# Attention of a two-layer hybrid decoder trunk: zero-padded full-size transposes and products against exact small tail pieces

## The chip, the cores and the metric

The kernel runs on one core of one Trainium2 chip. Its time is the device time of one execution in microseconds (us). The kernel before takes 839.63 us, the median of three runs from 839.44 to 839.78.

## What is computed

Two layers of a hybrid block run on 256 tokens with 16 meta tokens ahead of them, 272 in all, with 1024 channels. Per layer, cut to what matters:

```
h = rms_norm(r);  proj = h @ w_in           -> MLA latents, diff q/k/v, two gates
A: 8 heads of latent attention, q/k 96 wide (64 + 32 rotary), v 64 wide
B: 4 heads of differential attention: (softmax(q1 k1) - lam * softmax(q2 k2)) v,
   q/k 64 wide in each of the two maps, v 128 wide, then rms_norm per head
mix = (sigmoid(g_a) * out_a + sigmoid(g_b) * out_b) @ w_out
r = r + rms_norm(mix);  r = r + rms_norm(SwiGLU(rms_norm(r)))
```

All attention is causal, softmax is in float32, and the output is the 256 tokens without the meta tokens.

## The kernel before, in words

The activations lie transposed: channels on the 128 partitions, tokens along the free axis. Large products split each float32 operand into a high and a low part (float32r) and add three matmuls, `block()`, lines 1059 to 1061. Weights stream through a ring of eight slots; ScalarE makes the high part of each slot (line 321), VectorE the low part (line 660). SyncE issues the DMAs, GpSimd the rotary adds, the sums of squares and some memsets. The order of the work on each engine is written out by hand, with semaphores between the engines.

The attention is 12 units per layer: units 0 to 3 are the differential heads ("diff units"), units 4 to 11 the latent heads ("MLA units"). They are interleaved with the 16 weight tiles of the gate projection (eight channel chunks of three matmuls each). While gate tile i runs, unit u = i - 4 is worked on. On TensorE the order, for u above 0, is: `scores(u)`; chunks 0 and 1 of the gate tile; `pv(u - 1)` (line 1287); chunks 2 to 7; `transposes(u)` (line 1275). In the last four units `head_sums` stands ahead of chunk 5. `scores(0)` stands inside gate tile 3, and `pv(11)` inside the first tiles of the next stage ("oa").

Queries come in two chunks of 128 (tokens 16 to 143, part A, and 144 to 271, part B), keys in 128, 128 and 16. The 16 meta queries have a path of their own in layer 0 (`meta_rows`, `meta_transposes`, line 1250). `scores(u)` writes part B (272 keys) and part A (144 keys) into one bank and adds the causal mask with a third, bfloat16 matmul (line 1265) that counts the semaphore VectorE waits on. A diff unit has two such maps, on partitions 0 to 63 and 64 to 127, in two banks, and issues B, B, A, A, mask, mask. VectorE takes the negative maxima (lines 869 to 872), ScalarE the exponentials (450), VectorE scales them, and in a diff unit subtracts the second map (880 to 894). This is "the chain" of a unit: it ends in `e_t`, which `transposes(u)` reads.

`transposes(u)` makes five 128x128 transposes (line 1284). The tails of 16 keys are transposed as full blocks: `e_t` has 112 columns of zeros behind part A, and later transposes overwrite what the wide ones spill. ScalarE copies the 416 columns to SBUF (line 465), and `pv` multiplies them in three products (1299 to 1301; in layer 0 a fourth for the meta queries, 1298), each over all 128 rows. The rows of keys that do not exist are zeros, set by GpSimd's memsets (603, 612, 613) with semaphores `v_padded` and `probs_padded`. An MLA unit computes the 128 columns of a pair of heads and uses 64 of them. A float32 matmul that is not a transpose runs as two passes, so its lines show twice as many records.

`spread()` (line 1127) turns per-token factors of a norm into a row on all partitions by transposes of 128 columns, also for the 16 meta tokens. `keep_clock` issues small filler matmuls.

Of the kernel before, what the change touches and what calls it, by code (L numbers as in the profile page):

```python
# [49 lines left out]

B0, B1, A0, A1 = 0, 272, 272, 416
HEAD_SUMS = 448

E_COLS = A0 + 2 * P

T_A0, T_B0, T_A1, T_B1, T_B2 = 0, 128, 256, 272, 400
PT_COLS = 416
UNITS = DIFF_HEADS + MLA_HEADS
MAPS = 2 * DIFF_HEADS + MLA_HEADS

# [79 lines left out]
def build_trunk(nc: bass.Bass, xT, weights, gains, lam_in, consts, outT):  # L140
# [4 lines left out]
    with ctx:  # L145
# [30 lines left out]
        k_t = nc.alloc_sbuf_tensor_at("k_t", [P, MLA_HEADS, TOK], f32, offset=base + 4 * (RAW + 2 * RING) * SLOT + 3 * 4 * KC * TOK)  # L176
        lat_at = at
        (lat_hi, lat_lo), at = place(lat_at, [("lat_hi", [P, QC + KVC, TOK], f32r), ("lat_lo", [P, QC + KVC, TOK], f32r)])
        (e_t, pt, ptm), _ = place(lat_at, [("e_t", [P, 2, E_COLS], f32), ("pt", [P, 2, PT_COLS], f32), ("ptm", [P, UNITS, 16], f32)])
        assert _ <= at  # L180
        v_at = at
        (kv_t, dv_t), at = place(v_at, [("kv_t", [P, MLA_HEADS, TOK], f32), ("dv_t", [P, DIFF_HEADS, TOK], f32)])
# [53 lines left out]
        rope_in, rope_done, kr_ready = sem("rope_in"), sem("rope_done"), sem("kr_ready")  # L236
        k_copied, q_placed = sem("k_copied"), sem("q_placed")
        v_ready, v_copied = sem("v_ready"), sem("v_copied")
        v_padded, probs_padded = sem("v_padded"), sem("probs_padded")

        meta_half, meta_scores, meta_shift, meta_exp = (sem(n) for n in ("meta_half", "meta_scores", "meta_shift", "meta_exp"))
        meta_probs, meta_pt, meta_copied = sem("meta_probs"), sem("meta_pt"), sem("meta_copied")
# [67 lines left out]
        def _(act):  # L310
# [75 lines left out]
            for l in range(DEPTH):  # L386
# [45 lines left out]

                def v_evac(g):
                    act.wait_ge(v_ready, 3 * l + g + 1)
                    if g == 0:
                        act.wait_ge(v_padded, l + 1)
                    for c, (a, b) in enumerate(KEYS):
                        n = b - a
                        if g == 0:
                            act.activation(v_tok[0:n, c, 0:512], ps[4 + c][0:n, :], ACT.Copy).then_inc(v_copied, 1)  # L440
                        else:
                            act.activation(v_tok[0:n, c, 512 + 256 * (g - 1):768 + 256 * (g - 1)], ps[4 + c][0:n, 0:256], ACT.Copy).then_inc(v_copied, 1)
# [19 lines left out]
                def pt_evac(u):  # L462
                    act.wait_ge(pt_ready, UNITS * l + u + 1)
                    b = u % 2
                    act.activation(pt[:, b, :], ps[6][:, 0:PT_COLS], ACT.Copy).then_inc(pt_copied, 1)

                for i in range(16):
                    u = i - 4
                    if u < 0:
                        split(S("gate") + i + HI_AHEAD)  # L470
                        if i < 3:
                            v_evac(i)
                        elif l == 0:
                            act.wait_ge(meta_shift, 1)
                            act.activation(pm[:, 1, 0:128], pm[:, 0, 0:128], ACT.Exp, scale=MLA_SCALE)
                            act.activation(pm[:, 1, 128:256], pm[:, 0, 128:256], ACT.Exp, scale=DIFF_SCALE).then_inc(meta_exp, 1)
                        continue
                    exps(u)
                    if u >= 1:
                        hi_out(u - 1)  # L480
                    split(S("gate") + i + HI_AHEAD)
                    if u == 0 and l == 0:
                        act.wait_ge(meta_pt, 1)
                        act.wait_ge(probs_padded, 1)
                        act.activation(ptm[0:16, :, :], ps[7][0:16, 256:256 + 16 * UNITS].rearrange("p (a b) -> p a b", a=UNITS), ACT.Copy).then_inc(meta_copied, 1)
                    if u == UNITS - 1:

                        act.activation(idle_act, eps, ACT.Sqrt)
                    pt_evac(u)
                    if u == 5:  # L490

                        act.wait_ge(out_copied, UNITS * l + 4)
                        act.activation(b_t[:, :, t0:], od[:, :, t0:], ACT.Square).then_inc(od_squared, 1)
# [84 lines left out]
        def _(pool):  # L578
# [17 lines left out]
            for l in range(DEPTH):  # L596
                t0, K0 = T0(l), NORMS * l
                sum_squares(K0 + NQ, t0)
                sum_squares(K0 + NKV, 0)
                rope_add(l, 0, krope[64:96, :], b_t[64:96, 0, :])  # L600

                pool.wait_ge(rope_done, 4 * l + 1)
                pool.memset(v_tok[:, 2, :], 0.0).then_inc(v_padded, 1)
                pool.wait_ge(v_padded, l + 1)
                rope_add(l, 1, dqk[:, 0:4, t0:], rot["dq"][:, :, t0:])
                rope_add(l, 2, dqk[:, 4:8, :], rot["dk"])
                rope_add(l, 3, q_rot[:, :, t0:], rot["uq"][:, :, t0:])
                pool.wait_ge(rope_done, 4 * (l + 1))

                pool.wait_ge(pe_done, plan.tile_done[plan.tile[l, "ukv", MLA_HEADS - 1]])  # L610
                if l == 0:
                    pool.memset(ptm[:, :, :], 0.0)
                pool.memset(e_t[:, :, A1:E_COLS], 0.0).then_inc(probs_padded, 1)
                for m in range(KC):

                    pool.wait_ge(tile_free, plan.tile[l, "ob", m] + 1)
                    pool.tensor_tensor(gates[:, 8 + m, t0:], gates[:, 8 + m, t0:], gates[:, m, t0:], ALU.add).then_inc(mix_ready, 1)  # L617
                sum_squares(K0 + POST_MIX, t0)
                sum_squares(K0 + PRE_FFN, t0)

                def product(j, i=None):
                    o = 0 if i is None else RING * i
                    p = 0 if i is None else 4 * i
                    J = FC * l + j
                    pool.wait_ge(silu_done, J + 1 + p)
                    pool.wait_ge(tile_free, plan.tile[l, "gu", 0] + 2 * j + 2 + o)
                    if J >= 2:
                        pool.wait_ge(ff_lo_ready, J - 1 + p)
                    pool.tensor_tensor(pbuf[:, j % 2, t0:], sbuf_[:, j % 2, t0:], ubuf[:, j % 2, t0:], ALU.mult).then_inc(ff_prod, 1)  # L629

                product(0)
                product(1)
                with pool.Fori(0, 5) as i:
                    for j in range(2, 6):
                        product(j, i)
                sum_squares(K0 + POST_FFN, t0)
                if l < DEPTH - 1:
                    sum_squares(K0 + NORMS + PRE_MIX, 0)
# [408 lines left out]
        def _(pe):  # L1047
# [74 lines left out]

            def spread(K, bank, t0, col=0, count=True):

                for c, (a, _) in enumerate(token_chunks(t0)):

                    mm = pe.transpose(ps[bank][:, 64 + a:64 + a + P], rec[K % 2][:, col + c:col + c + 1].to_broadcast([P, P]), ident)
                if count:
                    mm.then_inc(norm_bc, 1)

# [18 lines left out]
            for l in range(DEPTH):  # L1149
# [104 lines left out]
                def scores(u):  # L1254
                    U = UNITS * l + u
                    if U:
                        pe.wait_ge(exp_ready, MAPS * l + first_map(u))
                    banks = (ps[4], ps[5]) if u < DIFF_HEADS else (ps[4 + u % 2],)
                    for bank, (q_b, k) in zip(banks, qk(u, 144, 272)):
                        pe.matmul(bank[:, B0:B1], q_b, k, start=True, stop=False)  # L1260
                    for bank, (q_a, k) in zip(banks, qk(u, 16, 144)):
                        pe.matmul(bank[:, A0:A1], q_a, k[:, 0:144], start=False, stop=False)
                    for bank in banks:
                        diagonals = bank[:, 144:432].rearrange("p (a b) -> p a b", a=2)[:, :, 0:P]
                        pe.matmul(diagonals, identb[:, :], maskb[:, None, :].to_broadcast([P, 2, P]), start=False, stop=True).then_inc(scores_ready, 1)

# [8 lines left out]
                def transposes(u):  # L1275


                    pe.wait_ge(probs_ready, UNITS * l + u + 1)
                    if u == 0:
                        pe.wait_ge(probs_padded, l + 1)  # L1280
                    e = e_t[:, 0 if u < DIFF_HEADS else u % 2, :]

                    for end, src in ((T_A1 + 16, A0 + P), (T_B2 + 16, B0 + 2 * P), (T_A0 + P, A0), (T_B0 + P, B0), (T_B1 + P, B0 + P)):
                        mm = pe.transpose(ps[6][:, end - P:end], e[:, src:src + P], ident)  # L1284
                    mm.then_inc(pt_ready, 1)

                def pv(u):
                    U = UNITS * l + u
                    pe.wait_ge(pt_copied, U + 1)
                    if U:  # L1290
                        pe.wait_ge(out_copied, U)
                    col = P * u if u < DIFF_HEADS else P * (DIFF_HEADS + (u - DIFF_HEADS) // 2)
                    v = [v_tok[:, c, col:col + P] for c in range(3)]
                    p = pt[:, u % 2, :]
                    if l == 0:

                        pe.wait_ge(meta_copied, 1)
                        pe.matmul(ps[7][:, 0:16], v[0], ptm[:, u, :], start=True, stop=True)
                    pe.matmul(ps[7][:, 16:TOK], v[0], p[:, T_A0:T_A1], start=True, stop=False)  # L1299
                    pe.matmul(ps[7][:, 128:TOK], v[1], p[:, T_A1:T_B2], start=False, stop=False)  # L1300
                    pe.matmul(ps[7][:, 256:TOK], v[2], p[:, T_B2:PT_COLS], start=False, stop=True).then_inc(pv_ready, 1)


                for i in range(16):
# [195 lines left out]
```

## Time and profile before

| | |
|---|---|
| profiled execution | 839.78 us, span 837.8 us |
| runs | 839.44, 839.63, 839.78 us |
| TensorE matmul busy | 820.7 us (98% of the span), 6711 instructions |
| VectorE busy | 611.0 us (73%), 1015 instructions |
| ScalarE busy | 460.1 us (55%), 754 instructions |
| GpSimd busy | 127.5 us (15%), 131 instructions |
| attention of layer 0 and of layer 1 | about 105 to 177 us and 523 to 591 us |

The busy time of TensorE counts the tails of matmuls that overlap, so it says that hardly any gap is left, not how well each matmul fills the array. For this kernel the useful figure is the distance between the starts of neighbouring matmuls. In a row such as `563.77 0.71 PE L1284 ... x5` five records are merged: the first begins at 563.77, the last ends 0.71 later. "PEld" is the load of the stationary operand ahead of a matmul; `128*16` after the names is rows by columns of that operand, and the shape behind it is that of the moving operand. The granted clock is 1.00 nearly everywhere.

### The profile page before, as it was taken

What the parts mean: (1) busy time and instruction counts of PE and PEld (TensorE: products, weight loads), DVE (VectorE), ACT (ScalarE), POOL (GpSimd) and SP (SyncE); (2) the same over time, 40 slices, a digit from 0 to 9 for tenths busy, and PEclk for the clock granted to TensorE, in tenths of its full rate; (3) what the DMA queues carried; (4) which work ended last, traced back from release to release, by engine and by line L of the source; (5) the groups of instructions that cost most, each with busy time, mean ns of one, the idle gap of its engine ahead of it and who ended that gap; (6) DMA issues with size and microseconds to landing.
All of it is one profiled execution on the core that took longest, in us unless ns stands there. A gap on an engine that the chain in (4) does not pass through costs nothing.

```text
span 837.8 us, 17756 instructions
## 1 busy us (share of the span) xinstructions
PE 820.7 (98%) x6711; PEld 805.3 (96%) x6711; DVE 611.0 (73%) x1015; ACT 460.1 (55%) x754; POOL 127.5 (15%) x131
## 2 busy tenths in 40 slices
PE   8999999999999999999999999999999999999995
PEld 8998999999999999999999999899999999999995
DVE  5899586569597666666668995866787877667763
ACT  6656555474565444455556556555665744545550
POOL 2112000004331111101112220000143111111010
PEclk9999999999999999999999999999999999999998
DMA  8666423225536555356653665233462665644631
GB/s 289 217 186 203 146 77 101 80 98 190 163 101 217 184 158 186 116 153 183 188 173 107 196 200 178 76 102 101 147 208 75 224 197 182 193 145 150 192 124 51
DMA packets 40554, 131.05 MB, mean 156 GB/s; under 512 B 4528, under 2 KB 5936, under 8 KB 40496
## 3 DMA queue, kind: packets, MB, share of 16 engines
q1 hardware_dynamic: 40496, 130.24, 48.8%
q8 instruction: 41, 0.67, 0.3%
q14 instruction: 17, 0.14, 0.1%
HBM read 129.18 MB, written 1.05 MB: 155 GB/s over the span
## 4 chain that ended last, share of the span: by engine, by line
PE 80%; DVE 14%; ACT 2%; issue 2%; DMA 1%; POOL 0%; SPq 0%; DVEq 0%; POOLq 0%
PE bank L1059 23%; PE bank L1061 22%; PE bank L1060 22%; DVE w_lo L660 4%; PE bank L1089 2%; PE bank L1284 2%; PE bank L1260 2%; PE bank L1108 1%; DVE h_lo L682 1%; PE bank L1299 1%; PE bank L1093 1%; DVE resid L697 1%; DVE tres L690 1%; DVE lat_lo L781 1%; ACT e_t L450 1%
## 5 line engine op out<-in xcount | busy, mean ns | idle before, releaser
L660 DVE TENSOR_TENSOR w_lo<-w_raw,w_hi 128x1024 fp32r<-128x1024 f32 x260 | 347.8, 1344 | 21.7 <-ACT w_hi L321 19.5
L1059 PE MATMUL bank<-h_hi,w_hi 128*128 128x272 f32 (+1 forms) x1232 | 358.3, 291 | 1.9 <-DVE lat L678 0.7
L1061 PE MATMUL bank<-h_hi,w_lo 128*128 128x272 f32 (+1 forms) x1232 | 352.8, 286 | 0.0
L1060 PE MATMUL bank<-h_lo,w_hi 128*128 128x272 f32 (+1 forms) x1232 | 351.8, 286 | 0.0
L321 ACT ACTIVATE w_hi<-w_raw 128x1024 fp32r<-128x1024 f32 x260 | 273.0, 1054 | 117.4 <-PE bank L1061 67.8
L1059 PEld LDWEIGHTS bank<-h_hi,w_hi 128*128 128x128 f32 x1232 | 232.6, 189 | 4.1 <-issue 2.2
L1061 PEld LDWEIGHTS bank<-h_hi,w_lo 128*128 128x128 f32 x1232 | 232.4, 189 | 0.0
L1060 PEld LDWEIGHTS bank<-h_lo,w_hi 128*128 128x128 f32 x1232 | 232.2, 188 | 0.0
L1061 PE MATMUL bank<-ff_hi,w_lo 128*128 128x272 f32 (+1 forms) x352 | 100.0, 284 | 0.0
L1059 PE MATMUL bank<-ff_hi,w_hi 128*128 128x272 f32 (+1 forms) x352 | 99.9, 284 | 0.0
L1060 PE MATMUL bank<-ff_lo,w_hi 128*128 128x272 f32 (+1 forms) x352 | 99.7, 283 | 0.0
L584 POOL TENSOR_TENSOR acc<-acc,sq 128x272 f32<-128x272 f32 (+1 forms) x54 | 52.6, 975 | 198.3 <-ACT sq L334 197.8
L629 POOL TENSOR_TENSOR pbuf<-sbuf,ubuf 128x272 f32<-128x272 f32 (+1 forms) x44 | 37.4, 849 | 210.2 <-DVE ubuf L1012 207.2
L1060 PEld LDWEIGHTS bank<-ff_lo,w_hi 128*128 128x128 f32 x352 | 66.3, 188 | 0.0
L1061 PEld LDWEIGHTS bank<-ff_hi,w_lo 128*128 128x128 f32 x352 | 66.1, 188 | 0.0
L1059 PEld LDWEIGHTS bank<-ff_hi,w_hi 128*128 128x128 f32 x352 | 66.1, 188 | 0.0
L1012 DVE TENSOR_TENSOR ubuf<-bank,rstd_h 128x272 f32<-128x272 f32 (+1 forms) x44 | 19.0, 432 | 48.2 <-PE bank L1061 48.2
L550 ACT ACTIVATE sbuf<-gbuf 128x272 f32<-128x272 f32 (+1 forms) x44 | 18.7, 425 | 54.1 <-DVE gbuf L1012 54.0
L617 POOL TENSOR_TENSOR gates<-gates 128x272 f32<-128x272 f32 (+1 forms) x16 | 15.7, 1003 | 208.9 <-DVE gates L678 208.9
L450 ACT ACTIVATE e_t<-bank,small 128x272 f32<-128x272 f32 x64 | 27.0, 431 | 31.0 <-DVE small L872 31.0
L1089 PE MATMUL bank<-h_hi,w_hi 128*128 128x272 f32 (+1 forms) x144 | 38.1, 291 | 1.5 <-DVE w_lo L714 1.1
L1089 PE MATMUL bank<-h_hi,w_lo 128*128 128x272 f32 (+1 forms) x144 | 37.2, 284 | 0.0
(195 smaller groups left out, 1101.0 us busy)
## 6 DMA issues: line engine op xcount, KB each, us to landing
w_raw<-weights SPq DMA_DIRECT2D x198, 512.0 KB, 3.8
w_raw<-weights SPq DMA_DIRECT2D x32, 384.0 KB, 3.1
w_raw<-weights SPq DMA_DIRECT2D x32, 320.0 KB, 2.8
resid<-x_t SPq DMA_DIRECT2D x4, 272.0 KB, 4.7
out_t<-resid SPq DMA_DIRECT2D x4, 256.0 KB, 2.1
cst<-consts SPq DMA_DIRECT2D x1, 544.0 KB, 5.7
y<-consts SPq DMA_DIRECT2D x1, 256.0 KB, 4.9
b_t<-lam SPq DMA_DIRECT2D x1, 256.0 KB, 5.7
```

The lines of the kernel that those rows point to most:

```text
L321: act.activation(w_hi[:, n % RING, :], w_raw[:, n % RAW, :], ACT.Copy).then_inc(hi_ready, 1)
L450: last = act.activation(e_t[:, e, a:b], ps[bank][:, a:b], ACT.Exp, bias=mx[u % 2][:, s + part:s + part + 1], scale=scale, accum_out=sm[u % ...
L550: act.activation(sbuf_[:, j % 2, t0:], gbuf[:, j % 2, t0:], ACT.Silu).then_inc(silu_done, 1)
L584: pool.tensor_tensor(acc[:, K % 2, t0:], acc[:, K % 2, t0:], sq[:, plan.sq_place[K, c], t0:], ALU.add).then_inc(sq_added, 1)
L629: pool.tensor_tensor(pbuf[:, j % 2, t0:], sbuf_[:, j % 2, t0:], ubuf[:, j % 2, t0:], ALU.mult).then_inc(ff_prod, 1)
L660: dve.tensor_tensor(w_lo[:, n % RING, :], w_raw[:, n % RAW, :], w_hi[:, n % RING, :].bitcast(f32), ALU.subtract).then_inc(lo_ready, 1)
L1012: dve.tensor_tensor(buf[:, j % 2, t0:], ps[(t + k) % BANKS][:, t0:TOK], rstd_h[:, t0:], ALU.mult).then_inc(tile_free, 1)
L1059: pe.matmul(dst, wh, hi, start=first, stop=False)
L1060: pe.matmul(dst, wh, lo, start=False, stop=False)
L1061: return pe.matmul(dst, wl, hi, start=False, stop=last)
L1089: pe.matmul(ps[t % BANKS][:, t0:TOK], w[:, n % RING, k * P:(k + 1) * P], src[k][0], start=k == 0 and q == 0, stop=False)
L1260: pe.matmul(bank[:, B0:B1], q_b, k, start=True, stop=False)
```

## The change

The zero padding and the full-size tail pieces go. `e_t` has 416 columns and `pt` 384; the tails of 16 keys get a buffer of their own, `pt_edge`, on 16 partitions. Their transposes become float32 products with a stationary operand of 128x16 (two passes each), copied by a second ScalarE instruction. `pv` reads only rows that exist: the tails are products over 16 rows, four products in place of three, and an MLA unit computes its own 64 columns, at output partition 0 or 64. The memsets and their semaphores go. `scores` of a diff unit finishes the first map with its mask before it begins the second. `spread` takes 16 rows and 16 columns for the meta tokens.

```diff
-        (e_t, pt, ptm), _ = place(lat_at, [("e_t", [P, 2, E_COLS], f32), ("pt", [P, 2, PT_COLS], f32), ("ptm", [P, UNITS, 16], f32)])
+        (e_t, pt, pt_edge, ptm), _ = place(lat_at, [("e_t", [P, 2, 416], f32), ("pt", [P, 2, 384], f32), ("pt_edge", [16, 2, 32], f32),
+                                                    ("ptm", [16, UNITS, 16], f32)])
...
-                    if g == 0:
-                        act.wait_ge(v_padded, l + 1)
...
-                    act.activation(pt[:, b, :], ps[6][:, 0:PT_COLS], ACT.Copy).then_inc(pt_copied, 1)
+                    act.activation(pt_edge[:, b, :], ps[6][0:16, 384:416], ACT.Copy)
+                    act.activation(pt[:, b, :], ps[6][:, 0:384], ACT.Copy).then_inc(pt_copied, 1)
...
-                pool.wait_ge(rope_done, 4 * l + 1)
-                pool.memset(v_tok[:, 2, :], 0.0).then_inc(v_padded, 1)
-                pool.wait_ge(v_padded, l + 1)
...
-                pool.wait_ge(pe_done, plan.tile_done[plan.tile[l, "ukv", MLA_HEADS - 1]])
-                if l == 0:
-                    pool.memset(ptm[:, :, :], 0.0)
-                pool.memset(e_t[:, :, A1:E_COLS], 0.0).then_inc(probs_padded, 1)
...
-                for c, (a, _) in enumerate(token_chunks(t0)):
-                    mm = pe.transpose(ps[bank][:, 64 + a:64 + a + P], rec[K % 2][:, col + c:col + c + 1].to_broadcast([P, P]), ident)
+                for c, (a, b) in enumerate(token_chunks(t0)):
+                    n = b - a
+                    mm = pe.transpose(ps[bank][:, 64 + a:64 + b], rec[K % 2][0:n, col + c:col + c + 1].to_broadcast([n, P]), ident[0:n, 0:n])
...
-                    banks = (ps[4], ps[5]) if u < DIFF_HEADS else (ps[4 + u % 2],)
-                    for bank, (q_b, k) in zip(banks, qk(u, 144, 272)):
+                    for m, (q_a, k) in enumerate(qk(u, 16, 144)):
+                        q_b = qk(u, 144, 272)[m][0]
+                        bank = ps[4 + m] if u < DIFF_HEADS else ps[4 + u % 2]
                         pe.matmul(bank[:, B0:B1], q_b, k, start=True, stop=False)
-                    for bank, (q_a, k) in zip(banks, qk(u, 16, 144)):
                         pe.matmul(bank[:, A0:A1], q_a, k[:, 0:144], start=False, stop=False)
-                    for bank in banks:
...
-                    for end, src in ((T_A1 + 16, A0 + P), (T_B2 + 16, B0 + 2 * P), (T_A0 + P, A0), (T_B0 + P, B0), (T_B1 + P, B0 + P)):
-                        mm = pe.transpose(ps[6][:, end - P:end], e[:, src:src + P], ident)
+                    for col, src in ((0, A0), (128, B0), (256, B0 + 128)):
+                        pe.transpose(ps[6][:, col:col + P], e[:, src:src + P], ident)
+                    for col, src in ((384, A0 + 128), (400, B0 + 256)):
+                        mm = pe.matmul(ps[6][0:16, col:col + 16], e[:, src:src + 16], ident[:, P - 16:P], start=True, stop=True)
...
-                    col = P * u if u < DIFF_HEADS else P * (DIFF_HEADS + (u - DIFF_HEADS) // 2)
-                    v = [v_tok[:, c, col:col + P] for c in range(3)]
-                    p = pt[:, u % 2, :]
+                    if u < DIFF_HEADS:
+                        o, n, col = 0, P, P * u
+                    else:
+                        h = u - DIFF_HEADS
+                        o, n, col = 64 * (h % 2), 64, 512 + 64 * h
+                    b = u % 2
                     if l == 0:
...
-                        pe.matmul(ps[7][:, 0:16], v[0], ptm[:, u, :], start=True, stop=True)
-                    pe.matmul(ps[7][:, 16:TOK], v[0], p[:, T_A0:T_A1], start=True, stop=False)
-                    pe.matmul(ps[7][:, 128:TOK], v[1], p[:, T_A1:T_B2], start=False, stop=False)
-                    pe.matmul(ps[7][:, 256:TOK], v[2], p[:, T_B2:PT_COLS], start=False, stop=True).then_inc(pv_ready, 1)
+                        pe.matmul(ps[7][o:o + n, 0:16], v_tok[0:16, 0, col:col + n], ptm[:, u, :], start=True, stop=True)
+                    pe.matmul(ps[7][o:o + n, 16:TOK], v_tok[:, 0, col:col + n], pt[:, b, 0:256], start=True, stop=False)
+                    pe.matmul(ps[7][o:o + n, 144:TOK], v_tok[:, 1, col:col + n], pt[:, b, 256:384], start=False, stop=False)
+                    pe.matmul(ps[7][o:o + n, 128:144], v_tok[0:16, 1, col:col + n], pt_edge[:, b, 0:16], start=False, stop=False)
+                    pe.matmul(ps[7][o:o + n, 256:TOK], v_tok[0:16, 2, col:col + n], pt_edge[:, b, 16:32], start=False, stop=True).then_inc(pv_ready, 1)
```

## Rows read from the trace of the kernel before

**Rows 1.** Page, chain that ended last: share of the span by engine.
```profile
PE 80%; DVE 14%; ACT 2%; issue 2%; DMA 1%; POOL 0%; SPq 0%; DVEq 0%; POOLq 0%
```
**Rows 2.** Windows: stretch, length, busy us (count) of five engines, clock, DMA, GB/s.
```profile
20.00:24.00 4.00, 4.00 (x22) 4.00 (x22) 1.82 (x4) 1.35 (x3) 0.00 (x0) 0.58 0.85 277
...
523.00:545.00 22.00, 21.24 (x170) 19.18 (x169) 19.27 (x58) 12.15 (x38) 0.00 (x0) 1.00 0.23 73
545.00:591.00 46.00, 46.00 (x366) 44.68 (x365) 28.48 (x75) 26.92 (x62) 0.00 (x0) 1.00 0.32 104
```
**Rows 3.** Timeline of PE, an MLA unit of layer 1: start us, length us, instruction.
```profile
563.77 0.71 PE L1284 MATMUL bank<-cst,e_t 128*128 128x128 f32 x5
564.31 0.62 PE L1260 MATMUL bank<-k_t,q_t 96*128 96x272 f32 x2
```
**Rows 4.** Timeline of PE, a diff unit of layer 1, transposes to gate tile.
```profile
531.34 0.76 PE L1284 MATMUL bank<-cst,e_t 128*128 128x128 f32 x5 [0.26 <-DVE e_t L894]
532.03 0.73 PE L1260 MATMUL bank<-dqk_t 64*128 64x272 f32 x4
532.59 0.41 PE L1262 MATMUL bank<-dqk_t 64*128 64x144 f32 x4
532.94 0.39 PE L1265 MATMUL bank<-maskb,identb 128*128 128x256 bf16 x2
533.09 0.36 PE L1059 MATMUL bank<-h_hi,w_hi 128*128 128x256 f32 x1
```
**Rows 5.** Timeline of PE, end of that unit's gate tile.
```profile
536.79 0.28 PE L1061 MATMUL bank<-h_hi,w_lo 128*128 128x256 f32 x1
537.33 0.33 PE L1284 MATMUL bank<-cst,e_t 128*128 128x128 f32 x1 [0.26 <-DVE e_t L894]
```
**Rows 6.** Waits of PE: who waited for whom, us in total, times, longest.
```profile
PE bank L1284 <- DVE e_t L894: 1.0, 4, 0.3
```
**Rows 7.** Timeline of PE, pv of an MLA unit of layer 1.
```profile
560.62 0.28 PE L1061 MATMUL bank<-h_hi,w_lo 128*128 128x256 f32 x1
560.74 0.59 PE L1299 MATMUL bank<-pt,v_tok 128*128 128x256 f32 x2
561.17 0.41 PE L1300 MATMUL bank<-pt,v_tok 128*128 128x144 f32 x2
561.41 0.29 PE L1301 MATMUL bank<-pt,v_tok 128*128 128x16 f32 x2
561.55 0.36 PE L1059 MATMUL bank<-h_hi,w_hi 128*128 128x256 f32 x1
```
**Rows 8.** Groups by line and form: busy us, mean ns, idle before. Meta product, layer 0.
```profile
L1298 PE MATMUL bank<-ptm,v_tok 128*128 128x16 f32 x24 | 3.6, 225 | 0.0
```
**Rows 9.** Timeline of PE, from the gate tile into scores(0), layer 1.
```profile
519.80 0.28 PE L1061 MATMUL bank<-h_hi,w_lo 128*128 128x256 f32 x1
520.01 0.50 PE L1260 MATMUL bank<-dqk_t 64*128 64x272 f32 x2
```
**Rows 10.** Timeline of PE, meta transposes of layer 0 and the matmul behind.
```profile
103.99 0.76 PE L1250 MATMUL bank<-cst,pm 16*16 16x16 f32 x24
104.68 0.39 PE L1059 MATMUL bank<-h_hi,w_hi 128*128 128x272 f32 x1
```
**Rows 11.** Timeline of PE, v_transposes(0): eight to 128, then four to 16 partitions.
```profile
88.02 1.47 PE L1213 MATMUL bank<-cst,dv_t 128*128 128x128 f32 x12
```
**Rows 12.** Timeline of PE, spread of the head norms, layer 0.
```profile
178.31 1.47 PE L1127 MATMUL bank<-cst,small 128*128 128x128 f32 x12
```
**Rows 13.** Timeline of DVE and ACT, second map of the unit of Rows 4.
```profile
534.10 0.43 DVE L869 TENSOR_REDUCE small<-bank 128x1 f32<-128x272 f32 x1
...
535.06 0.49 ACT L450 ACTIVATE e_t<-bank,small 128x272 f32<-128x272 f32 x1
```
**Rows 14.** Timeline of ACT, copy of the transposed probabilities behind Rows 3.
```profile
564.51 0.52 ACT L465 ACTIVATE pt<-bank 128x416 f32<-128x416 f32 x1 [1.17 <-PE bank L1284]
```
**Rows 15.** Timeline of POOL, the rotary add behind the memset of line 603.
```profile
51.39 3.33 POOL L593 TENSOR_TENSOR dqk_t<-dqk_t,b_t 128x1088 f32<-128x1088 f32 x1 [8.69 <-DVE b_t L824]
```

More of the change, by code:

```diff
@@ L52 @@
 HEAD_SUMS = 448
-E_COLS = A0 + 2 * P
-T_A0, T_B0, T_A1, T_B1, T_B2 = 0, 128, 256, 272, 400
-PT_COLS = 416
 UNITS = DIFF_HEADS + MLA_HEADS
@@ L238, in build_trunk @@
         v_ready, v_copied = sem("v_ready"), sem("v_copied")
-        v_padded, probs_padded = sem("v_padded"), sem("probs_padded")
         meta_half, meta_scores, meta_shift, meta_exp = (sem(n) for n in ("meta_half", "meta_scores", "meta_shift", "meta_exp"))
@@ L483, in _ @@
                         act.wait_ge(meta_pt, 1)
-                        act.wait_ge(probs_padded, 1)
-                        act.activation(ptm[0:16, :, :], ps[7][0:16, 256:256 + 16 * UNITS].rearrange("p (a b) -> p a b", a=UNITS), ACT.Copy).then_inc(meta_copied, 1)
+                        act.activation(ptm[:, :, :], ps[7][0:16, 256:256 + 16 * UNITS].rearrange("p (a b) -> p a b", a=UNITS), ACT.Copy).then_inc(meta_copied, 1)
                     if u == UNITS - 1:
@@ L1278, in transposes @@
                     pe.wait_ge(probs_ready, UNITS * l + u + 1)
-                    if u == 0:
-                        pe.wait_ge(probs_padded, l + 1)
                     e = e_t[:, 0 if u < DIFF_HEADS else u % 2, :]
-                    for end, src in ((T_A1 + 16, A0 + P), (T_B2 + 16, B0 + 2 * P), (T_A0 + P, A0), (T_B0 + P, B0), (T_B1 + P, B0 + P)):
-                        mm = pe.transpose(ps[6][:, end - P:end], e[:, src:src + P], ident)
+                    for col, src in ((0, A0), (128, B0), (256, B0 + 128)):
+                        pe.transpose(ps[6][:, col:col + P], e[:, src:src + P], ident)
+                    for col, src in ((384, A0 + 128), (400, B0 + 256)):
+                        mm = pe.matmul(ps[6][0:16, col:col + 16], e[:, src:src + 16], ident[:, P - 16:P], start=True, stop=True)
                     mm.then_inc(pt_ready, 1)
```

## The prediction

> **What bounds the kernel.** I read the chain of waits first: TensorE holds 80% of it [rows 1]. The windows then show where there is slack. In the MLA stretch of layer 1 TensorE is busy 46.00 of 46 us; in the diff stretch 21.24 of 22 [rows 2]. What is missing there stands in the waits: four transposes wait for `e_t` [rows 6]. So in the attention every TensorE nanosecond added or saved moves the end, except in four diff units. Last I read the timeline for the distance between starts, since busy time hides it.
>
> **Prices, from starts.** A 128-column transpose costs 0.109 us: from 563.77, five bring the next form to 564.31 [rows 3]. A tail pass of 16 columns under a 128-column operand costs 0.11, its load: L1301 starts at 561.41 and the gate resumes at 561.55 with a matmul of 0.36 instead of 0.28, so effectively at 561.63, two passes in 0.22 [rows 7]. With a 16-column operand a pass costs 0.025: 24 in 0.76 [rows 10].
> The price that matters is the pause at a change of the rows that a matmul uses. From 128 to 96 rows there is none [rows 3]. To 64 rows there is [rows 4]: the last transpose starts about 531.83 (0.76 less its 0.27), L1260 at 532.03, 0.20 later instead of 0.11, and its load is uncovered, which makes the first pass 0.49 instead of 0.39: 0.10 more. Behind a gate matmul it is the same: 0.21, then 0.50 [rows 9]. On the way out of 16 rows the last L1250 starts at 104.58 (0.17 long) and the gate at 104.68, with 0.39 instead of 0.29 [rows 10]. So a switch costs the rest of the last matmul (0.20 behind 128 or 256 columns, 0.10 behind 16), and then the load alone: 0.10 for 128 columns, about 0.015 for 16, and 0.05 for 64, half of 128.
> No float32 product here changes only the columns of its operand. From below that costs nothing: v_transposes(0) ends in four transposes of 128x16 after eight of 128x128, twelve in 1.47 us, an even 0.109 [rows 11]. From above it costs as much as a change of rows. I take the upper end, since the new forms are products, and the products with small operands nearest to them pause [rows 10]; the lower end is a rival below.
> The Trainium skill, TensorEngine Tiling (Array Packing), section Tiling Modes, counts 128x64 and 128x32 as modes like 64x128 and says that "Changing tiling mode (not just tile) drains the TensorE". Its Restrictions say that column tiling excludes float32 transposes, which would explain their even pitch. By this rule the sum is 22.1 us, without it for columns 16.9; no row here decides.
>
> **(a) Transposes.** Three full ones stay. From the third's start: before, the next form is effective at 3 x 0.109 = 0.33. After: pause 0.20, four passes starting over 0.09, 0.10 + 0.10 to get out, 0.50. That is +0.17 where an MLA unit or the oa tiles follow (9 per layer, 18): +3.1. Before a diff unit (3 per layer) the switch to 64 rows was there already: 0.22 + 0.20 + 0.10 = 0.52, now 0.50: -0.2. Sum +2.9; -1.1 without the column pause.
>
> **(b) pv.** Before, from the last L1061 to the effective gate matmul: 1.01 us [rows 7]. After, MLA unit: 0.21 pause, 0.05 load, 0.215 + 0.215 + 0.109 for the streams to the last 128-column pass, 0.20 pause into 16 rows, 0.05 load, three more passes at 0.055, 0.20 out: 1.42, so +0.41. Diff unit (128 columns): 0.12 in, the same streams, 0.20 + 0.10, three more passes at 0.11, 0.20 out: 1.50, so +0.48. In layer 0 the meta product (two passes [rows 8] under a 128-column load, 0.22 before) now begins in 16 rows: for MLA 0.39 over before, for diff 0.77. Sum: 8 x 0.41 + 4 x 0.48 + 8 x 0.39 + 4 x 0.77 = +11.4; 10.2 without the column pause.
> The Trainium skill, TensorE: Matmul & The Clock Gate, section LDWEIGHTS (loading the stationary operand), makes a load proportional to the columns, in ns the columns over 1.2. For 64 columns that is an estimate of 0.053 us; the trace agrees in kind, with 0.11 us for 128 and less than 0.03 for 16 [rows 7, 10], so the sum would hardly move.
>
> **(c) Scores of the diff units.** Before, the two maps run side by side: four L1260 records take 0.73, where two take 0.62 in an MLA unit with a covered load [rows 3, 4]; the first mask starts 0.91 behind 532.03, and the gate, at 533.09 and 0.08 long in its load, is effective 1.14 behind it. After, a 128-row mask stands between the maps, and the second cannot run beside the first: 0.90 to mask 1, 0.21 pause, 0.90 to mask 2, 0.12 to the gate: 2.13. So +0.99 in 8 units: +7.9. The lower bound is 0, if the maps still overlap.
>
> **(d) Spread.** With meta tokens there are 12 of them (layer 0: three latent and pre-norms, four heads, three others; layer 1: two). Before, two pitches, 0.22 of the twelve in 1.47 [rows 12]. After, among running work: 0.20 pause, 0.055 load, 0.10 pause, 0.055 load: +0.19. Seven stand so; five follow a wait that has already drained the engine, +0.05 to +0.19 each. Sum +1.7, bounds 0.6 and 2.3.
>
> **(e) What TensorE stopped waiting for.** In the unit that starts at 532.03 the gate tile's last matmul is at 536.79, so transposes could start at 536.91; they start at 537.33 and the first is 0.055 long in its load [rows 5]: 0.47 lost, four times [rows 6], 1.9. After, TensorE comes 0.99 + 0.48 later. The chain is later too: VectorE takes the second map's maximum from 534.10, but mask 2 now ends near 532.03 + 2.01 + 0.39 = 534.43, +0.33, and ScalarE, which began that map at 535.06 without a gap [rows 13], follows by as much. 1.47 is more than 0.47 + 0.33, so all four waits go: -1.9. TensorE is late next.
>
> **(f) Copies and memsets.** The `pt_edge` copy costs ScalarE between 0 and 0.52 (the big one's duration [rows 14]); I take 0.2. The copy before ends at 565.03 [rows 14]. `pv` comes behind scores (from 564.31, some 0.75) and two gate chunks (6 x 0.117), about 565.75, so even 0.52 is hidden. Unhidden it would be 24 x 0.2 = 4.8. Only unit 11, whose `pv` comes soon after, shows some of it: +0.1. The memset of line 603 was covered: GpSimd then stood idle 8.69 us for VectorE [rows 15]. The other two, and their waits, precede the first transposes by far: 0. No queue behind them gets anything earlier.
>
> **Sum.** 2.9 + 11.4 + 7.9 + 1.7 - 1.9 + 0.1 = +22.1 on the profiled execution's own 839.78 us, which lies 0.15 over the median of 839.63. From the median: 861.7.
>
> **Rivals.**
> Column changes are free (0.17). For: the even pitch of the narrow transposes [rows 11]. Then (a) is -1.1 and (b) 10.2: +16.9, 856.5 us.
> The maps still overlap (0.04). For: the loads of the second map touch other rows. Against: the mask uses all 128 rows and paused in that place [rows 4]. (c) falls to 0: 853.8.
> The clock falls (0.08). In 20 to 24 us it was granted 0.58 [rows 2], which loses 0.42 of 4 us, 1.7. Once per diff unit that is 13.4: 875. For: more pauses and short passes. Against: 1.00 in the diff stretch, waits of 0.4 us included [rows 2].
> Faster (0.02). If small forms paid only for what they load and stream, with no pause anywhere, the edge passes would save 0.12 per unit (-2.8), pv would give +0.3 in all, the switches around diff scores -1.6, spread -1.0 and the waits -1.9: 832.6. The place is the switch behind `transposes` and in `pv`; it decides only if the maps also stay side by side, for serial maps alone give back 7.2. Against: the pauses that are there [rows 4, 9, 10].
> The change does not reach the end (0.03), as though chains and not TensorE set the pace: 839.6. Against: 46.00 of 46.
>
> **How the numbers follow.** My own case has 0.66, with 858 to 866 from the bounds of (d) and some 10% of the pauses. Its 861.7 is the forecast. The range 854.5 to 866.5 takes in the free-column case and leaves out the clock, the overlap and the two others, 0.17. Faster by over 0.2%: 0.02; within 0.2% (1.7 us, about what a measurement of this kernel can tell from no change): 0.03; slower: 0.95.
>
> **What would show it.** In the new trace an MLA unit's `pv` from the last L1061 to the gate should take 1.42 us, with starts 0.2 apart where the operand's shape changes; the first edge product should start 0.20 behind the third transpose (0.11 in the first rival). The records of the two maps should no longer pair, and diff scores should take 2.1 us. The waits of line 1284 for `e_t` should be gone. MLA units should grow by 0.6 us, diff units of layer 1 by 1.0. The forecast is wrong if the pauses are much shorter than 0.2, if VectorE's chain ends last in diff units, or if the clock drops in the attention.

## The result

The changed kernel takes 861.38 us (median of four runs, 860.65 to 861.54) against 839.70 (four runs, 839.44 to 840.35) in the same comparison: ratio 1.0254, 95% interval 1.0242 to 1.0267. It is slower by 21.7 us; 22.1 were forecast. Two single executions ran slow, at a mean granted clock of 0.72 and 0.75 (1054.57 us with the transposes undone, 987.56 us of the kernel before), and all figures below leave them out, save the 839.78 us of the kernel before, which would be 839.69 without its own.

The chain of waits and the windows of the kernel after answer [rows 1] and [rows 2]. First the shares of the chain by engine:

```profile
PE 84%; DVE 12%; issue 2%; ACT 1%; DMA 1%; POOL 0%; SPq 0%; DVEq 0%; POOLq 0%
```

Then windows of the diff units and of the MLA units of layer 1 (stretch, length, busy time and count of PE, PEld, DVE, ACT, POOL, granted clock, DMA share, GB/s):

```profile
536.00:558.00 22.00, 22.00 (x159) 19.06 (x158) 16.65 (x52) 11.08 (x38) 0.00 (x0) 1.00 0.24 73
559.00:604.00 45.00, 45.00 (x351) 39.27 (x350) 27.44 (x71) 21.00 (x58) 0.00 (x0) 1.00 0.28 89
```

TensorE has 84% of the chain instead of 80%, the diff stretch has no gap left, and the clock stays at 1.00. There are 159 matmul records in 22 us where there were 170. The engine counts as busy all the time and does less: the busy figure includes the ends of matmuls during which nothing else runs.

Where it is lost shows in an MLA unit of layer 1. The timeline of PE around its transposes (start us, length us, instruction; a merged row is its first start to its last end), beside [rows 3]:

```profile
583.06 0.49 PE L1266 MATMUL bank<-cst,e_t 128*128 128x128 f32 x3
583.49 0.27 PE L1268 MATMUL bank<-cst,e_t 128*16 128x16 f32 x4
583.68 0.50 PE L1246 MATMUL bank<-k_t,q_t 96*128 96x272 f32 x1
```

The third transpose starts at 583.28 (0.49 less its own 0.27). Before, the next one came 0.11 later; now the first edge product starts at 583.49, 0.21 later. (The rows are rounded; the trace has 0.20 for this distance.) The four edge passes start within 0.09. Scores start 0.11 after the last of them, and the first pass of scores takes 0.50 instead of 0.39, because no running matmul covers its load: the load is bare. Two pauses stand around work that is 0.1 us long.

The timeline of PE around `pv` of the same kernel, beside [rows 7]:

```profile
585.19 0.28 PE L1045 MATMUL bank<-h_hi,w_lo 128*128 128x256 f32 x1
585.40 0.65 PE L1286 MATMUL bank<-pt,v_tok 128*64 128x256 f32 x2
585.88 0.38 PE L1287 MATMUL bank<-pt,v_tok 128*64 128x128 f32 x2
586.20 0.28 PE L1288 MATMUL bank<-pt_edge,v_tok 16*64 16x16 f32 x2
586.33 0.26 PE L1289 MATMUL bank<-pt_edge,v_tok 16*64 16x16 f32 x2
586.53 0.39 PE L1043 MATMUL bank<-h_hi,w_hi 128*128 128x256 f32 x1
```

Each place where the operand's shape changes (128x128 to 128x64, to 16x64, and back) has a gap between starts that streaming does not explain: 0.21 at the way in, 0.21 behind the second L1287 (585.99), and at the way out 0.13 behind the last pass of L1289 (586.40), plus a bare load. From 585.19 to the effective gate matmul (586.53 + 0.39 - 0.28) it is 1.45 us; before it was 1.01.

The same view of a diff unit of layer 1, beside [rows 4]:

```profile
546.25 0.49 PE L1266 MATMUL bank<-cst,e_t 128*128 128x128 f32 x3
546.67 0.27 PE L1268 MATMUL bank<-cst,e_t 128*16 128x16 f32 x4
546.87 0.72 PE L1246 MATMUL bank<-dqk_t 64*128 64x272 f32 x2
547.43 0.40 PE L1247 MATMUL bank<-dqk_t 64*128 64x144 f32 x2
547.76 0.28 PE L1250 MATMUL bank<-maskb,identb 128*128 128x256 bf16 x1
547.98 0.72 PE L1246 MATMUL bank<-dqk_t 64*128 64x272 f32 x2
548.54 0.41 PE L1247 MATMUL bank<-dqk_t 64*128 64x144 f32 x2
548.88 0.28 PE L1250 MATMUL bank<-maskb,identb 128*128 128x256 bf16 x1
548.91 0.37 PE L1043 MATMUL bank<-h_hi,w_hi 128*128 128x256 f32 x1
```

Where L1260 was x4 in 0.73 us [rows 4] there is now x2 in 0.72, twice: the maps ran side by side before and run one after the other now. From 546.87 to the effective gate matmul it is 2.13 us; it was 1.14. The time from one unit to the next is 6.99 us (539.88 to 546.87 at the start of scores) against 5.99.

Last, the timeline of VectorE in that unit: the second map's maximum, which the longer scores delay (beside [rows 13]).

```profile
548.15 0.44 DVE L853 TENSOR_REDUCE small<-bank 128x1 f32<-128x272 f32 x1 [1.03 <-PE bank L1250]
...
549.20 0.44 DVE L853 TENSOR_REDUCE small<-bank 128x1 f32<-128x272 f32 x1 [0.19 <-PE bank L1250]
```

It starts 2.33 behind the start of scores, where it was 2.07: 0.26 later, for a forecast of 0.33. The waits of TensorE no longer hold a row for `e_t` [rows 6].

The starts of three landmarks (first scores of each layer, spread of the head norms) divide the loss. The column "forecast" sums the terms of the prediction by the stretch they fall in; the prediction gave only the sum. Its four waits are put down by the trace before, one in layer 0 and three in layer 1.

| stretch, us | before | after | difference | forecast |
|---|---|---|---|---|
| start to scores(0), layer 0 | 100.50 | 101.18 | +0.68 | about +0.5 |
| scores(0) to head spread, layer 0 | 77.81 | 89.09 | +11.28 | +11.2 |
| the head spread to scores(0), layer 1 | 341.70 | 342.60 | +0.90 | +1.2 |
| scores(0) to head spread, layer 1 | 71.83 | 81.00 | +9.17 | +9.2 |
| the rest | 245.95 | 245.94 | 0.0 | 0 |

So 20.5 of the 22.0 us by which the span grew lie in the 24 units.

### The profile page after: what moved, and what is told of

It is laid out like the page before. It is cut to its first block, busy times and chain, and to the rows that moved or that the text cites. A ratio compares the mean times of both kernels' runs of the same rounds, so it can differ in the third digit from the quotient of the medians.

```text
span 859.8 us, 17962 instructions
## 1 busy us (share of the span) xinstructions
PE 843.6 (98%) x6807; PEld 811.7 (94%) x6807; DVE 612.6 (71%) x1015; ACT 462.2 (54%) x778; POOL 124.1 (14%) x126
## 4 chain that ended last, share of the span: by engine, by line
PE 84%; DVE 12%; issue 2%; ACT 1%; DMA 1%; POOL 0%; SPq 0%; DVEq 0%; POOLq 0%
PE bank L1043 23%; PE bank L1045 22%; PE bank L1044 22%; DVE w_lo L644 4%; PE bank L1073 3%; PE bank L1246 2%; PE bank L1286 2%; PE bank L1077 1%; PE bank L1092 1%; PE bank L1266 1%; PE bank L1247 1%; PE bank L1111 1%; DVE lat_lo L765 1%; DVE h_lo L666 1%; DVE resid L681 1%
```

## The experiments

The theory on record was that TensorE pays at each change of the operand's shape, in rows or in columns, the rest of its last matmul and then a bare load. The rivals were free column changes, a cost of short streams as such, and chains that hide or double the effect. For the sums below I compare the stretches of the table, which are steadier than the whole: the start-up alone, up to the first scores, lay between 99.0 and 101.2 us in the traces of all kernels, with no relation to the edits.

### Scores: one part alone, and undone

Alone in the kernel before:

```diff
-                    banks = (ps[4], ps[5]) if u < DIFF_HEADS else (ps[4 + u % 2],)
-                    for bank, (q_b, k) in zip(banks, qk(u, 144, 272)):
+                    for m, (q_a, k) in enumerate(qk(u, 16, 144)):
+                        q_b = qk(u, 144, 272)[m][0]
+                        bank = ps[4 + m] if u < DIFF_HEADS else ps[4 + u % 2]
                         pe.matmul(bank[:, B0:B1], q_b, k, start=True, stop=False)
-                    for bank, (q_a, k) in zip(banks, qk(u, 16, 144)):
                         pe.matmul(bank[:, A0:A1], q_a, k[:, 0:144], start=False, stop=False)
-                    for bank in banks:
```

> The kernel before with only the new order of scores in the diff units (first map with its mask, then the second). Drain theory: the 128-row mask between the two 64-row maps costs a pause in and a pause out and ends their overlap, 0.99 us in each of 8 diff units, +7.9; the four waits for e_t (1.9) vanish, since TensorE comes 0.99 later and the chain only 0.33. 839.7 + 6.0 = 845.7 us. Rival, the waits stay because the chain is delayed as much: 847.6. Rival, the order costs nothing by itself and the loss sits in the products: 837.8 to 839.7.

Measured: 845.40 us against 839.81, ratio 1.0071 (1.0057 to 1.0085). The stretch of layer 0 grew by 3.47, that of layer 1 by 2.61, 6.1 together. The two layers differ as the waits do: four diff units at 0.99 are 3.96; layer 0 got back one wait of 0.47, layer 1 three. The waits of PE have no row for `e_t` there.

Undone in the changed kernel (the same lines the other way):

> The changed kernel with the old order of scores (B, B, A, A, mask, mask). Drain theory: -7.9 to 853.5 us. The waits for e_t stay away or nearly so, since pv of a diff unit still makes TensorE 0.48 later, just what was waited before. Rival, the four waits come back: 855.4.

Measured: 853.30 us, ratio to before 1.0166 (1.0150 to 1.0181), 8.1 under the changed kernel; the stretches fell by 4.01 and 4.05. Both together settle this part, and its price is the same in either surrounding. The waits did not come back, as was expected: `pv` of a diff unit alone makes TensorE 0.5 us later, about the 0.47 that it had waited.

### The transposes undone in the changed kernel

```diff
-                    for col, src in ((0, A0), (128, B0), (256, B0 + 128)):
-                        pe.transpose(ps[6][:, col:col + P], e[:, src:src + P], ident)
-                    for col, src in ((384, A0 + 128), (400, B0 + 256)):
-                        mm = pe.matmul(ps[6][0:16, col:col + 16], e[:, src:src + 16], ident[:, P - 16:P], start=True, stop=True)
+                    for col, src in ((288, B0 + 2 * P), (272, A0 + P), (0, A0), (128, B0), (256, B0 + P)):
+                        mm = pe.transpose(ps[6][:, col:col + P], e[:, src:src + P], ident)
```

> The changed kernel with the five full 128-column transposes of before (padded e_t and its memset back); the separate edge copy and the new pv stay. Drain theory: transposes leave in an even pitch again, -0.17 at 18 places and +0.03 at 6, -2.9: 858.5 us. Rival, a change of only the columns of the operand is free: then this part cost nothing or less, and the time stays at 861.4 or rises to 862.5.

Measured: 858.56 us, 2.8 under the changed kernel; ratio to before 1.0227 (1.0208 to 1.0245). The stretches fell by 1.43 and 1.42, 2.85. Between 128x128 and 128x16 only the columns of the operand change, and free column changes would have left the time at 861.4 or above. So the first rival falls here. This edit also turns products back into transposes; the next one changes columns alone.

### Columns alone

The kernel before, where `pv` of an MLA unit computes its own 64 columns; all rows stay 128.

```diff
+                    if u < DIFF_HEADS:
+                        o, n, col = 0, P, P * u
+                    else:
+                        h = u - DIFF_HEADS
+                        o, n, col = 64 * (h % 2), 64, 512 + 64 * h
-                    v = [v_tok[:, c, col:col + P] for c in range(3)]
+                    v = [v_tok[:, c, col:col + n] for c in range(3)]
...
-                    pe.matmul(ps[7][:, 16:TOK], v[0], p[:, T_A0:T_A1], start=True, stop=False)
+                    pe.matmul(ps[7][o:o + n, 16:TOK], v[0], p[:, T_A0:T_A1], start=True, stop=False)
```

> The kernel before, where pv of an MLA unit computes only its own 64 columns (output partition 0 or 64); all rows stay 128 and the padding stays. It isolates a change of columns. Drain theory: in layer 1 0.21 + 0.05 to get in, the four streams, two tail passes at 0.055, 0.20 out, 1.19 instead of 1.02; in layer 0 1.31 instead of 1.25; +1.9 in all, 841.6 us. Rival, column changes do not drain and only the smaller load counts: -1.0, 838.7 us.

Measured: 841.46 us against 839.78, ratio 1.0022 (1.0013 to 1.0032). The stretches grew by 0.60 and 1.23, 1.8 together. The timeline of PE around one such `pv`:

```profile
560.79 0.28 PE L1061 MATMUL bank<-h_hi,w_lo 128*128 128x256 f32 x1
561.00 0.65 PE L1303 MATMUL bank<-pt,v_tok 128*64 128x256 f32 x2
561.49 0.41 PE L1304 MATMUL bank<-pt,v_tok 128*64 128x144 f32 x2
561.73 0.24 PE L1305 MATMUL bank<-pt,v_tok 128*64 128x16 f32 x2
561.90 0.39 PE L1059 MATMUL bank<-h_hi,w_hi 128*128 128x256 f32 x1
```

The way in is 0.21 between starts instead of 0.12 [rows 7], with a bare load behind it. Half of the operand's columns shorten no stream. The smaller loads of the two tail passes do not pay for both pauses.

The opposite, the changed kernel with 128 columns again in the MLA units:

```diff
-                        o, n, col = 64 * (h % 2), 64, 512 + 64 * h
+                        o, n, col = 0, P, P * (DIFF_HEADS + h // 2)
```

> The changed kernel, where pv of an MLA unit computes the 128 columns of its pair again; the tails stay on 16 rows. One pause fewer per unit (the way into 128x64), but loads of 0.11 instead of 0.055. Drain theory: layer 1 1.51 instead of 1.44 per unit, layer 0 2.04 instead of 1.66: +3.6, 865.0 us; the 16 rows are the costly part, not the 64 columns. Rival, the 64 columns are to blame for most of the loss in MLA units: under 861.

Measured: 865.16 us, ratio to before 1.0299 (1.0283 to 1.0316), 3.8 over the changed kernel; the stretches grew by 3.02 and 0.58. So the 64 columns hurt without the 16-row tails and help once those are there. The short passes go by the load of their operand: L1288 and L1289 start 0.24 apart with 128 columns (589.18 and 589.42 in this run) and 0.13 apart with 64 (586.20 and 586.33 above). In layer 0 the meta product is one more short product of that kind. By this the 16-row tails are the costly part of `pv`; no run changes them alone.

### The price of a switch by itself

Two kernels add the same 40 short matmuls to the kernel before; they differ in the operand's shape alone.

```diff
                         inside = {2: lambda: pv(u - 1)}
+                        if 4 <= u < UNITS - DIFF_HEADS:
+                            for c in (3, 4, 5, 6, 7):
+                                inside[c] = lambda: pe.matmul(ps[6][:, 416:432], identb[:, 0:P], identb[:, 0:16], start=True, stop=True)
```

The second has `ps[6][0:16, 416:432], identb[0:16, 0:16], identb[0:16, 0:16]`.

> The kernel before with 40 added bfloat16 matmuls of 16 columns with a 128x128 operand, one before each of gate chunks 3 to 7 in units 4 to 7 of both layers, into unused columns of bank 6. No change of shape. Each costs what its load and short stream take, 0.06 to 0.11 us: +2.4 to +4.4, 842 to 844 us.

> The same 40 places, but the added matmul has a 16x16 operand. Drain theory: 0.21 pause in, 0.015 load, 0.10 pause and 0.10 load out, less the 0.12 that the gate matmul has anyway: +0.31 each, +12.3, 852.0 us. Rival, it is the short stream and not the change of shape that costs: as with the 128x128 operand or less, under 844 us.

Measured: 845.05 us (ratio 1.0060, 1.0044 to 1.0076) and 851.77 (1.0138, 1.0122 to 1.0154), both against 839.78. By the stretches the 128x128 form costs 2.56 and 2.52 for 20 each, 0.13 us a piece, and the 16x16 form 5.98 and 5.93, 0.30 a piece. The timeline of PE in the first:

```profile
128.96 0.29 PE L1061 MATMUL bank<-h_hi,w_lo 128*128 128x272 f32 x1
129.09 0.18 PE L1317 MATMUL bank<-identb 128*128 128x16 bf16 x1
129.13 0.37 PE L1059 MATMUL bank<-h_hi,w_hi 128*128 128x272 f32 x1
```

and in the second:

```profile
129.06 0.29 PE L1061 MATMUL bank<-h_hi,w_lo 128*128 128x272 f32 x1
129.28 0.17 PE L1317 MATMUL bank<-identb 16*16 16x16 bf16 x1
129.38 0.40 PE L1059 MATMUL bank<-h_hi,w_hi 128*128 128x272 f32 x1
```

With 16x16 the short matmul waits 0.22 instead of 0.13, and the next starts 0.10 later with a bare load instead of 0.04 later with a partly covered one. That is the switch. For the 128x128 form I had expected 0.06 to 0.11, and it is 0.13. I read the rows so: the gate matmul is effective at 129.21 (129.13 + 0.37 - 0.29), 0.12 behind the start of the short one, about the time of its own float32 load, 0.11, which so short a stream cannot cover. So the short stream costs too, but 0.17 of the 0.30 comes with the change of shape.

### Spread undone in the changed kernel

```diff
-                for c, (a, b) in enumerate(token_chunks(t0)):
-                    n = b - a
-                    mm = pe.transpose(ps[bank][:, 64 + a:64 + b], rec[K % 2][0:n, col + c:col + c + 1].to_broadcast([n, P]), ident[0:n, 0:n])
+                for c, (a, _) in enumerate(token_chunks(t0)):
+                    mm = pe.transpose(ps[bank][:, 64 + a:64 + a + P], rec[K % 2][:, col + c:col + c + 1].to_broadcast([P, P]), ident)
```

> The changed kernel with the old spread (three 128-column transposes also with the meta tokens). Drain theory: -0.19 at seven places inside running work, about -0.05 to -0.08 at five behind a wait, -1.6: 859.8 us. Rival, what stands behind a wait is off the end: 860.0. Rival, the small transposes save streaming and cost nothing: 862.3 or more.

Measured: 860.66 us, 0.7 under the changed kernel where 1.6 were expected, with the ratio to before 1.0249 (1.0235 to 1.0263). The intervals overlap, so the whole time does not tell. The trace of the changed kernel shows it in the head spread (start to end of twelve in one row, beside [rows 12]):

```profile
190.27 2.14 PE L1111 MATMUL bank<-cst,small 16*128 16x16 f32 x12
192.17 0.37 PE L1043 MATMUL bank<-am_hi,w_hi 128*128 128x272 f32 x1
```

The twelve take 2.14 instead of 1.47. From the head spread to the next landmark it is 47.16 before, 47.83 in the changed kernel and 47.16 with this part undone. The spreads behind it, up to the scores of layer 1, give 0.02 to 0.06 each against the kernel with this part undone, 0.2 in all.

What the three spreads of the start-up cost shows in the chain of waits. The first transfer of weights, which stands at the head of the chain and which no edit touches, takes 4.89 us in the changed kernel and 4.36 before, and the chain is 0.53 late from there on. The first spread then holds the chain for 0.59 us instead of 0.51. Behind it the chain is 0.65 late and stays 0.65 to 0.70 late up to the first scores, and the two latent spreads, at 50 us, do not stand in the chain of either kernel. Of the 0.68 us of the start-up, 0.53 is thus the transfer and about 0.1 the edit. In all the spreads cost 0.9 + 0.1 = 1.0 us, not 1.7.

### Two ways to be faster than before

Two costs in the profile before can go without a change of shape: the waits for `e_t` and the meta product of layer 0. The first edit lets `scores` of the next unit fill the wait:

```diff
+SWAP = (1, 2, 3)
...
-                        scores(u)
+                        if u - 1 not in SWAP:
+                            scores(u)
...
-                        inside = {2: lambda: pv(u - 1)}
+                        inside = {3 if u - 1 in SWAP else 2: lambda: pv(u - 1)}
...
                     if u >= 0:
+                        if u in SWAP:
+                            scores(u + 1)
                         transposes(u)
```

> The kernel before, where TensorE issues scores(u + 1) ahead of transposes(u) for units 1 to 3, and pv of these units one gate chunk later. scores fills the time in which TensorE waited for e_t. VectorE's own period in a diff unit is 5.99 less its idle 0.24, so it becomes the bound at 5.75 us and only half of the 0.47 comes back: -0.24 at each of four waits, 838.8 us. Rival, the whole wait comes back: 837.9. Rival, the copy of the probabilities is now late for pv: 839.7 or more.

Measured: 837.91 us against 840.04, ratio 0.9974 (0.9965 to 0.9983). All of the wait came back, 0.56 in layer 0 and 1.39 in layer 1, not half. Two things were wrong in my expectation. I had taken VectorE's period from its starts and idle times and overlooked that its instructions overlap by up to 0.1 us when none of them waits: its period is now 5.66 us, not 5.75. And VectorE does not set TensorE's pace here, though TensorE is faster (5.51 us from one start of scores to the next, 530.54 to 536.05): with scores ahead of them the transposes start 0.86 us after `e_t` is ready in the first swapped unit of layer 1, 0.72 after it in the second and 0.18 in the third. The slack shrinks, but three units do not use it up. The timeline of PE:

```profile
530.54 0.73 PE L1261 MATMUL bank<-dqk_t 64*128 64x272 f32 x4
531.10 0.41 PE L1263 MATMUL bank<-dqk_t 64*128 64x144 f32 x4
531.45 0.39 PE L1266 MATMUL bank<-maskb,identb 128*128 128x256 bf16 x2
531.67 0.71 PE L1285 MATMUL bank<-cst,e_t 128*128 128x128 f32 x5
```

Scores stand ahead of the transposes, which follow without a wait, in 0.71 instead of 0.76.

The second edit gives the meta queries' 16 columns a place ahead of the 256 others, copied there by GpSimd, so that one 128-row product covers both:

```diff
-                        pe.wait_ge(meta_copied, 1)
-                        pe.matmul(ps[7][:, 0:16], v[0], ptm[:, u, :], start=True, stop=True)
-                    pe.matmul(ps[7][:, 16:TOK], v[0], p[:, T_A0:T_A1], start=True, stop=False)
+                        pe.wait_ge(meta_placed, u + 1)
+                        pe.matmul(ps[7][:, 0:TOK], v[0], pt[:, u % 2, 0:16 + T_A1], start=True, stop=False)
+                    else:
+                        pe.matmul(ps[7][:, 16:TOK], v[0], p[:, T_A0:T_A1], start=True, stop=False)
...
+                if l == 0:
+                    pool.wait_ge(meta_copied, 1)
+                    for u in range(UNITS):
+                        if u >= 2:
+                            pool.wait_ge(pv_ready, u - 1)
+                        pool.tensor_copy(pt[:, u % 2, 0:16], ptm[:, u, :]).then_inc(meta_placed, 1)
```

> The kernel before, where the meta queries' 16 columns of each unit stand ahead of the 256 others in pt (copied there by GpSimd, which is idle), so that layer 0 needs no product of its own for them: 12 products of two passes go (0.22 each), and the first product streams 272 columns instead of 256 (0.013 more in each of two passes). Same shapes, no switch: -0.19 x 12 = -2.3, 837.4 us. Rival, GpSimd's small copy comes late and pv waits for it: 839.7 or more.

Measured: 837.90 us against 840.04, ratio 0.9975 (0.9965 to 0.9986). The stretch of layer 0 fell by 1.76, not by 2.3. The waits of PE (who waited for whom, us in total, times, longest) show that part of the rest went into the chain:

```profile
PE bank L1290 <- DVE e_t L900: 1.2, 4, 0.4
```

TensorE reaches the transposes of the diff units earlier and waits longer for the chain, 1.2 for 1.0 in total, 0.4 for 0.3 at most [rows 6]. The distance between transposes shows the whole of it. From those of the first diff unit of layer 0 to those of the fourth it is 18.24 us before (107.04 to 125.28) and 18.23 in this run (107.17 to 125.40): over these three units the chain sets the pace, and the 3 x 0.19 = 0.57 saved in them are lost again. 2.33 less 0.57 is the 1.76.

Both edits in one kernel:

> Both of the last two edits in one kernel: 839.7 - 0.9 - 2.3 = 836.5 us if they are independent. The meta product's part in layer 0 makes TensorE earlier by 0.19 per unit, which the one diff unit of layer 0 that waits gives back: 836.7.

Measured: 835.09 us against 840.04, ratio 0.9942 (0.9928 to 0.9955), 4.9 us faster than before, where 3.0 to 3.2 were expected. The two stretches fell by 2.89 and 1.40. 2.89 is 0.56 for the waits and 2.33 for the meta product, so with the waits gone the whole of the 2.3 is kept: together they give more than the sum of what each gave (2.1 and 2.1).

## Why the prediction came out as it did

What bounds: right for the attention. TensorE was full there, and what lengthened its work in the units reached the end. In the start-up it was not so, see (d).

Prices: right. The pause was 0.20 to 0.21 behind a full matmul and 0.10 to 0.13 behind a short one; a bare load was 0.10 for 128 columns. The choice that the rows left open, whether a change of the columns alone pauses, was decided by two experiments. The Trainium skill, TensorEngine Tiling (Array Packing), section Tiling Modes, has the rule that a change of the tiling mode drains TensorE. With the 0.20 to 0.21 from 128x128 to 128x16 and to 128x64 the trace agrees.

(a) +2.9 forecast, 2.85 measured by undoing it. (b) +11.4 forecast. Per unit in layer 1 it was 1.45 for 1.42 in MLA and 1.51 for 1.50 in diff units. It was not undone as a whole: 11.5 is what the two stretches leave for it (20.45 less 2.85 less 8.0 plus the waits 1.9). (c) +7.9 forecast, 8.1 measured by undoing it and 8.0 by adding it (6.1 and the 1.9 of waits). (e) -1.9: the waits are gone. The kernel with scores alone (3.96 less 3.47, 3.96 less 2.61) and the kernel that fills the waits (0.56 and 1.39) show the amounts by layer. The chain came 0.26 later for the forecast 0.33, which changes nothing here.

(d) is the term that was mis-sized: +1.7 forecast, about 1.0 measured. The four heads cost 0.67 for 0.76, but the spreads behind them 0.02 to 0.06 each, for 0.05 to 0.19, and the three of the start-up about 0.1 for 0.57. There I had counted by TensorE alone, in a stretch whose windows I had not put into the argument: from 24 to 86 us of the kernel before VectorE is busy 60.33 of 62 us, and its work stands in the chain of waits there. That the whole profiled time came so near is in part luck. Its start-up was 0.53 us longer by the first transfer of weights, which no edit touches and which took 4.33 to 5.63 us in the traces of the other kernels whose chain starts with it at 1.67, and that stands in the place of most of what (d) lacks. The terms as measured (2.85 + 11.5 + 8.0 + 1.0 - 1.9) give about +21.5.

(f) Right as to place, and smaller: the `pt_edge` copy takes 0.19 us on ScalarE (row below), but the big copy starts 0.09 behind it and is shorter than before, 0.46 for 0.52, so the two end 0.03 later than the one did. No `pv` waits for them, that of unit 11 neither, where +0.1 was forecast. That the removed memsets gave nothing was not tested by itself.

The timeline of ACT, copies behind the transposes of an MLA unit, beside [rows 14]:

```profile
583.79 0.19 ACT L458 ACTIVATE pt_edge<-bank 16x32 f32<-16x32 f32 x1 [1.52 <-PE bank L1268]
583.88 0.46 ACT L459 ACTIVATE pt<-bank 128x384 f32<-128x384 f32 x1
```

Of the rivals, free columns fell with the transposes and the columns alone, the overlapping maps with the scores, the clock with the windows, and the two others with the time.

## What to carry to other kernels

When TensorE is the bound, price small pieces of work by the shape of their stationary operand as well as by their columns: here a matmul of 16 streamed columns that kept the shape of its neighbours cost 0.13 us, and the exact one of 16x16 cost 0.30 with the way in and out. Group matmuls of one shape; above all, do not put a full-size one between two half-height ones that could run side by side (8.0 us in eight units). Where an engine waits for a chain, first fill the wait with work that is ready, and then take work away: as long as the wait is there, the chain takes back part of what was saved (0.57 of 2.33 us in layer 0).

## What the hardware showed that I had not expected

A bfloat16 matmul of 16 streamed columns with an unchanged 128x128 operand costs 0.13 us between float32r matmuls, more than the 0.06 to 0.11 that I had put down for its stream and its own load. By the rows it leaves the next load of 0.11 uncovered, which was not tested by itself. And VectorE's instructions overlap by up to 0.1 us when they need not wait, so that a period summed from a trace with waits in it (5.75) was longer than the one it could keep (5.66).
